# Loading the first weights piece and the table of columns from ScalarE's DMA queue

## The chip, the cores and the metric

One Trainium2 chip, all eight of its cores. Each core runs the same program on its own 256 of the 2048 tokens; nothing passes between the cores. The metric is the time of one execution on the device in microseconds, that of the slowest core. A profiled execution gives a trace of every core; its span runs from the first to the last instruction.

## The reference

One decoder layer in float32: x is normalised by its root mean square and projected to the columns of three head groups, whose results are normalised, joined, projected and added to x; a gated feed-forward network of width 2816 follows.

```
proj = rms_norm(x) @ w_in                     # 2048 x 1024 by 1024 x 1792
attn = sliding_window_attention(q, k, v)      # window 128, 8 query heads, 2 key/value heads
conv = b * conv3(c * h)                       # causal, width 3, 256 channels
memo = cross_attention(q_m, rms_norm(mem) @ w_mem_kv)   # 4 heads, 256 memory rows
x = x + concat(rms_norm(attn), rms_norm(conv), rms_norm(memo)) @ w_out
x = x + (silu(xn @ w_gate) * (xn @ w_up)) @ w_down
```

## The kernel before

**Tiling.** A core holds its tokens as two slots of 128 rows (slots 1 and 2) and the 128 rows before them (slot 0, the halo), needed for the window and the convolution. All weights are laid out by the host as 46 pieces of 128 partitions by 2048 columns (1 MB). Every piece goes through a buffer of four raw slots. ScalarE writes its high part (the value rounded to the matmul's format) and VectorE its low part (the rest); TensorE then forms each product in three passes, high by high, high by low and low by high (lines 154 to 156). The activations are split in the same way, after TensorE has turned them with an identity matrix (line 382) and VectorE has multiplied them by the gains of the norm.

**The order.** Every engine runs a list written out by hand, and waits on semaphores. Nothing is planned at run time. SyncE issues all loads in one list (lines 347 to 364): identity, first half of slot 1's x, the table of columns, quarter 0 of piece 0, second half of slot 1's x, quarters 1 to 3 of piece 0, slot 2's x, piece 1, slot 0's x, piece 2, the two tiles of mem, pieces 3 to 5, the masks, and the other pieces. From piece 4 on a load waits until the piece four before it has been split.

**The start, by engine.** The first two pieces are the k, v and memory-query columns, for the two halves of the 1024 rows of the contraction. Piece 0 is loaded and split in four quarters of 512 columns, each a chunk of 128 contraction rows. The steps that the change touches are these:

- TensorE: warm-up matmuls, `turn_x(1)` in two halves, products of slot 1 with quarters 0 and 1 (`project_a(0, 1, range(0, 2))`), `turn_x(2)`, products of slot 1 with quarters 2 and 3, products of slot 2 with all of piece 0 (`project_a(0, 2)`), `turn_x(0)`, and so on (lines 668 to 681). Each chunk of slot 1's products waits for that quarter's low part.
- ScalarE: load of its table of functions (line 944), a wait for the columns, high part of quarter 0 (line 780), high part of the first half of slot 1 (line 786), quarters 1 to 3, slot 2's first half, slot 1's second half, squares of slot 1, the four quarters of piece 1 (lines 944 to 954).
- VectorE: gains of slot 1's first half (line 1102), low part of quarter 0 (line 1090), of slot 1's first half (line 1109), of quarters 1 to 3, then the gains of slot 2's first half and slot 1's second half, and their low parts (lines 1273 to 1283).
- GpSimd waits for the columns (line 1426) before its small preparations.

Of the kernel before, what the change touches and what calls it, by code (L numbers as in the profile page):

```python
# [66 lines left out]
CHUNK = PIECE // 4  # L67
# [177 lines left out]
def build(nc, d, out):  # L245
    with ExitStack() as ctx:
# [3 lines left out]
        m = memory(nc, ctx)  # L250
# [8 lines left out]
        s = Parts()  # L259
# [49 lines left out]
        def wait_split(engine, i):  # L309

            engine.wait_ge(s.low_ready, highs_after(i))
# [14 lines left out]
        with nc.Block() as block:  # L326
            @block.sync
            def _(sp):
                def load(i):
                    if i >= RAW_SLOTS:  # L330

                        wait_split(sp, i - RAW_SLOTS)
                    sp.dma_start(m.raw[:, i % RAW_SLOTS, :], d["pieces"][i]).then_inc(s.raw_in[i % RAW_SLOTS], 16)

                def load_first_x(half):
                    part = slice(half * D // 2, (half + 1) * D // 2)
                    sp.dma_start(m.y[:, 0, part], d["x"][1][:, part]).then_inc(s.first_x_in[half], 16)

                def load_x(slot):
                    to = m.halo[:, :] if slot == 0 else m.y[:, slot - 1, :]  # L340
                    sp.dma_start(to, d["x"][slot]).then_inc(s.x_in[slot], 16)

                def load_first(c):
                    part = slice(c * CHUNK, (c + 1) * CHUNK)
                    sp.dma_start(m.raw[:, 0, part], d["pieces"][0][:, part]).then_inc(s.first_in[c], 16)  # L345

                sp.dma_start(m.ident[:, :], d["ident"]).then_inc(s.ident_in, 16)
                load_first_x(0)
                sp.dma_start(m.cols[:, :], d["cols"]).then_inc(s.cols_in, 16)
                load_first(0)  # L350
                load_first_x(1)
                for c in range(1, 4):
                    load_first(c)
                load_x(2)
                load(1)
                load_x(0)
                load(2)
                for i in range(MT):
                    sp.dma_start(m.mem[:, i, :], d["mem"][i]).then_inc(s.mem_in[i], 16)
                for i in range(3, 6):  # L360
                    load(i)
                sp.dma_start(m.mask[:, :, :, :], d["masks"]).then_inc(s.mask_in, 16)
                for i in range(6, PIECES):
                    load(i)
                for t in range(T):
                    for n in range(2):
                        sp.wait_ge(s.y_final, 2 * t + n + 1)
                        cols_n = slice(n * BANK, (n + 1) * BANK)
                        sp.dma_start(out[t][:, cols_n], m.y[:, t, cols_n]).then_inc(s.stored, 16)
                sp.wait_ge(s.stored, 16 * 2 * T)  # L370
# [392 lines left out]
            def _(act):  # L763
# [172 lines left out]
                def high_hidden(p, t):  # L936
                    use = U[f"hT{p}{t}"]
                    use.wait_full(act)
                    if p >= 2 and t == 0:
                        wait_used(act, down_piece(p - 2))  # L940
                    act.activation(m.hh[:, p % 2, :, own(t)], use[:, 0:2 * P].rearrange("p (c q) -> p c q", c=2),  # L941
                                   ACT.Copy).then_inc(s.hh_ready, 1)

                act.preload_act_table_set(ACT_SET)
                act.wait_ge(s.cols_in, 16)
                high_chunk(0, 0)
# [585 lines left out]
```

## Time and profile before

| | us |
|---|---|
| median of 3 runs | 324.58 |
| the runs | 324.18, 324.58, 341.37 |
| profiled execution, its time | 323.54 |
| its span on the slowest core (core 5) | 321.7 |
| spans of the eight cores | 319.8 to 321.7 |
| busy on core 5: TensorE, weight load, VectorE, ScalarE, GpSimd | 305.9, 246.6, 184.2, 170.9, 18.2 |

The time of the execution lies 1.84 us over the span of its slowest core. TensorE is busy for 95% of the span. All DMAs but 18 packets run on one queue, SyncE's, which moves 53.58 MB. The engines' names in the rows: PE is TensorE (PEld its weight load), ACT ScalarE, DVE VectorE, POOL GpSimd, SPq the issues of SyncE's queue. A timeline row has the start and the duration in us, the engine, the line, the operation, output and inputs, and in brackets the idle time before it with what ended it. A tile is named by its first user: slots 1 and 2 are in `x_then_y`, the turned x times the gains in `mem_kv`, and slot 0 in `halo_rows`.

### The profile page before, as it was taken

What the parts mean: (1) busy time and instruction counts of PE and PEld (TensorE: products, weight loads), DVE (VectorE), ACT (ScalarE), POOL (GpSimd) and SP (SyncE); (2) the same over time, 40 slices, a digit from 0 to 9 for tenths busy, and PEclk for the clock granted to TensorE, in tenths of its full rate; (3) what the DMA queues carried; (4) which work ended last, traced back from release to release, by engine and by line L of the source; (5) the groups of instructions that cost most, each with busy time, mean ns of one, the idle gap of its engine ahead of it and who ended that gap; (6) DMA issues with size and microseconds to landing.
All of it is one profiled execution on the core that took longest, in us unless ns stands there. A gap on an engine that the chain in (4) does not pass through costs nothing.

```text
span 321.7 us, 3956 instructions; the slowest of 8 cores (319.8 to 321.7 us)
## 1 busy us (share of the span) xinstructions
PE 305.9 (95%) x1505; PEld 246.6 (77%) x1505; DVE 184.2 (57%) x238; ACT 170.9 (53%) x269; POOL 18.2 (6%) x67
## 2 busy tenths in 40 slices
PE   6799999999678999999999999999999999999996
PEld 5578887898364788788888888888888888888884
DVE  0495894986938638946454544536455364454513
ACT  1388769898298855574425344353352534425310
POOL 1001312011021110000000000000000000000000
PEclk9999999999979999999999999999999999999999
DMA  6999994541130333338645546455463544630003
GB/s 78 334 304 334 336 344 131 201 175 58 72 132 19 125 120 131 132 130 269 249 136 197 195 141 231 152 176 217 141 252 132 209 182 152 238 133 0 2 0 130
DMA packets 8946, 53.82 MB, mean 167 GB/s; under 512 B 1120, under 2 KB 1248, under 8 KB 3040
## 3 DMA queue, kind: packets, MB, share of 16 engines
q1 hardware_dynamic: 8928, 53.58, 48.4%
q8 instruction: 12, 0.20, 0.2%
q14 instruction: 6, 0.05, 0.0%
HBM read 52.52 MB, written 1.05 MB: 167 GB/s over the span
## 4 chain that ended last, share of the span: by engine, by line
PE 76%; DVE 10%; ACT 6%; DMA 3%; issue 2%; SPq 2%; POOL 1%; DVEq 0%; ACTq 0%
PE bank L154 24%; PE bank L156 23%; PE bank L155 23%; DVE weights_low L1085 4%; DMA x_then_y<-in_x 3%; PE bank L382 2%; DVE probs L1175 2%; ACT probs L895 2%; PE bank L645 1%; DVE row_max L1180 1%; ACT weights_high L771 1%; SPq L345 1%; ACT probs_turned L906 1%; ACT probs L887 1%; PE bank L566 1%
## 5 line engine op out<-in xcount | busy, mean ns | idle before, releaser
L1085 DVE TENSOR_TENSOR weights_low<-weights_raw,weights_high 128x2048 fp32r<-128x2048 f32 x44 | 100.9, 2294 | 66.3 <-ACT weights_high L771 66.3
L771 ACT ACTIVATE weights_high<-weights_raw 128x2048 fp32r<-128x2048 f32 x44 | 84.0, 1911 | 31.7 <-PE bank L156 31.7
L154 PE MATMUL bank<-weights_high,y_high 128*128 128x512 f32 x176 | 70.5, 401 | 0.0
L156 PE MATMUL bank<-weights_high,y_low 128*128 128x512 f32 x176 | 69.5, 395 | 0.0
L155 PE MATMUL bank<-weights_low,y_high 128*128 128x512 f32 x176 | 69.5, 395 | 0.0
L156 PEld LDWEIGHTS bank<-weights_high,y_low 128*128 128x128 f32 x176 | 33.0, 187 | 8.1
L154 PEld LDWEIGHTS bank<-weights_high,y_high 128*128 128x128 f32 x176 | 33.0, 188 | 7.8 <-issue 0.3
L155 PEld LDWEIGHTS bank<-weights_low,y_high 128*128 128x128 f32 x176 | 33.0, 188 | 7.5
L154 PE MATMUL bank<-weights_high,hid_high 128*128 128x512 f32 x88 | 35.7, 406 | 0.0
L155 PE MATMUL bank<-weights_low,hid_high 128*128 128x512 f32 x88 | 34.7, 395 | 0.0
L156 PE MATMUL bank<-weights_high,hid_low 128*128 128x512 f32 x88 | 34.7, 395 | 0.0
L941 ACT ACTIVATE hid_high<-bank 128x256 fp32r<-128x256 f32 x22 | 8.4, 386 | 38.0 <-PE bank L645 38.0
L934 ACT ACTIVATE silu_gate<-bank,rstd_y 128x256 f32<-128x256 f32 x22 | 10.4, 475 | 31.2 <-PE bank L156 31.2
L1264 DVE SCALAR_TENSOR_TENSOR hidden<-bank,rstd_y,silu_gate 128x256 f32<-128x256 f32 x22 | 10.6, 481 | 17.4 <-ACT silu_gate L934 17.4
L1270 DVE TENSOR_TENSOR hid_low<-bank,hid_high 128x256 fp32r<-128x256 f32 x22 | 9.2, 422 | 18.8 <-ACT hid_high L941 18.7
L156 PEld LDWEIGHTS bank<-weights_high,hid_low 128*128 128x128 f32 x88 | 16.5, 187 | 4.0
L155 PEld LDWEIGHTS bank<-weights_low,hid_high 128*128 128x128 f32 x88 | 16.6, 188 | 3.5
L154 PEld LDWEIGHTS bank<-weights_high,hid_high 128*128 128x128 f32 x88 | 16.5, 188 | 3.5
L154 PE MATMUL bank<-weights_high,mix_high 128*128 128x512 f32 x32 | 13.9, 436 | 2.9 <-DVE mix_low L1245 2.9
L154 PE MATMUL bank<-weights_high,x_high 128*128 128x512 f32 (+1 forms) x40 | 15.9, 398 | 0.3 <-DVE x_low L1109 0.3
L156 PE MATMUL bank<-weights_high,x_low 128*128 128x512 f32 (+1 forms) x40 | 15.3, 383 | 0.0
L155 PE MATMUL bank<-weights_low,x_high 128*128 128x512 f32 (+1 forms) x40 | 15.3, 383 | 0.0
(199 smaller groups left out, 418.3 us busy)
## 6 DMA issues: line engine op xcount, KB each, us to landing
weights_raw<-in_pieces SPq DMA_DIRECT2D x45, 1024.0 KB, 5.3
mask<-in_masks SPq DMA_DIRECT2D x1, 1536.0 KB, 17.8
weights_raw<-in_pieces SPq DMA_DIRECT2D x4, 256.0 KB, 7.6
mem_rows<-in_mem SPq DMA_DIRECT2D x2, 512.0 KB, 16.3
out<-x_then_y SPq DMA_DIRECT2D x4, 256.0 KB, 2.1
x_then_y<-in_x SPq DMA_DIRECT2D x2, 256.0 KB, 6.1
x_then_y<-in_x SPq DMA_DIRECT2D x1, 512.0 KB, 8.8
halo_rows<-in_x SPq DMA_DIRECT2D x1, 512.0 KB, 12.0
```

The source lines that it names most:

```text
L154: pe.matmul(out, sh, mh, start=start, stop=False)
L155: pe.matmul(out, sh, ml, start=False, stop=False)
L156: return pe.matmul(out, sl, mh, start=False, stop=stop)
L382: last = pe.transpose(use[:, c * P:(c + 1) * P], of[:, (at + c) * P:(at + c + 1) * P], m.ident[:, :])
L771: act.activation(weights(m.wh, i), m.raw[:, i % RAW_SLOTS, :], ACT.Copy).then_inc(s.high_ready, 1)
L895: last = act.activation(m.pr[:, h + n, 0:KEYS], m.pr[:, h + n, 0:KEYS], ACT.Copy, scale=m.rr[:, h + n:h + n + 1])
L934: act.activation(m.sg[:, t, :], use[:, 0:2 * P], ACT.Silu, scale=m.r["y"][:, t:t + 1]).then_inc(s.silu_ready, 1)
L941: act.activation(m.hh[:, p % 2, :, own(t)], use[:, 0:2 * P].rearrange("p (c q) -> p c q", c=2), ACT.Copy).then_inc(s.hh_ready, 1)
L1085: dve.tensor_tensor(weights(m.wl, i), m.raw[:, i % RAW_SLOTS, :], weights(m.wh, i), ALU.subtract).then_inc(s.low_ready, 1)
L1175: last = dve.scalar_tensor_tensor(out=m.pr[:, h + n, 0:KEYS].rearrange("p (b k) -> p b k", b=2), in0=use[:, n * KEYS:(n + 1) * KEYS].rearr ...
L1264: dve.scalar_tensor_tensor(out=m.hid[:, t, :], in0=use[:, 2 * P:BANK], scalar=m.r["y"][:, t:t + 1], in1=m.sg[:, t, :], op0=ALU.mult, op1=A ...
L1270: dve.tensor_tensor(m.hl[:, p % 2, :, own(t)], use[:, 0:2 * P].rearrange("p (c q) -> p c q", c=2), m.hh[:, p % 2, :, own(t)], ALU.subtract ...
```

## The change

The five loads, of the quarters of piece 0 and of the table of columns, leave SyncE's list. ScalarE issues them at the head of its own list, ahead of the load of its table: quarter 0, the columns, quarters 1 to 3. Their targets and semaphores stay the same, and so does every wait. SyncE's list is now identity, slot 1's x in two halves, slot 2's x, piece 1 and the rest as before.

```diff
--- before.py
+++ after.py
@@ -340,17 +340,9 @@
                     to = m.halo[:, :] if slot == 0 else m.y[:, slot - 1, :]
                     sp.dma_start(to, d["x"][slot]).then_inc(s.x_in[slot], 16)
 
-                def load_first(c):
-                    part = slice(c * CHUNK, (c + 1) * CHUNK)
-                    sp.dma_start(m.raw[:, 0, part], d["pieces"][0][:, part]).then_inc(s.first_in[c], 16)
-
                 sp.dma_start(m.ident[:, :], d["ident"]).then_inc(s.ident_in, 16)
                 load_first_x(0)
-                sp.dma_start(m.cols[:, :], d["cols"]).then_inc(s.cols_in, 16)
-                load_first(0)
                 load_first_x(1)
-                for c in range(1, 4):
-                    load_first(c)
                 load_x(2)
                 load(1)
                 load_x(0)
@@ -941,6 +933,14 @@
                     act.activation(m.hh[:, p % 2, :, own(t)], use[:, 0:2 * P].rearrange("p (c q) -> p c q", c=2),
                                    ACT.Copy).then_inc(s.hh_ready, 1)
 
+                def load_first(c):
+                    part = slice(c * CHUNK, (c + 1) * CHUNK)
+                    act.dma_start(m.raw[:, 0, part], d["pieces"][0][:, part]).then_inc(s.first_in[c], 16)
+
+                load_first(0)
+                act.dma_start(m.cols[:, :], d["cols"]).then_inc(s.cols_in, 16)
+                for c in range(1, 4):
+                    load_first(c)
                 act.preload_act_table_set(ACT_SET)
                 act.wait_ge(s.cols_in, 16)
                 high_chunk(0, 0)
```

## Rows read from the trace of the kernel before

**Rows 1.** Waits of TensorE on core 5: total us, times, longest us.

```profile
PE bank L382 <- DMA x_then_y<-in_x: 4.5, 3, 2.7
```

**Rows 2.** Chain of waits of core 5 in order: start, us, what.

```profile
5.98 8.84 DMA x_then_y<-in_x
15.93 0.70 DVE mem_kv L1102
16.66 0.64 ACT x_high L786
17.32 0.70 DVE x_low L1109
```

**Rows 3.** Cores: span, mean granted clock of TensorE.

```profile
core 0: 319.8 us, clock 0.995
core 3: 320.9 us, clock 0.989
core 5: 321.7 us, clock 0.995
```

**Rows 4.** Timelines of cores 0, 3, 5: the first product of slot 2.

```profile
16.06 0.50 PE L154 MATMUL bank<-weights_high,x_high 128*128 128x512 f32 x1 [0.33 <-DVE x_low L1109]
17.20 0.50 PE L154 MATMUL bank<-weights_high,x_high 128*128 128x512 f32 x1 [0.34 <-DVE x_low L1109]
18.07 0.50 PE L154 MATMUL bank<-weights_high,x_high 128*128 128x512 f32 x1 [0.33 <-DVE x_low L1109]
```

**Rows 5.** Timeline of SyncE's issues, core 5: start, us, instruction.

```profile
1.15 0.42 SPq L337 DMA_DIRECT2D x_then_y<-in_x  x1
3.03 2.90 SPq L345 DMA_DIRECT2D weights_raw<-in_pieces  x3
5.98 0.54 SPq L341 DMA_DIRECT2D x_then_y<-in_x  x1
6.55 0.78 SPq L333 DMA_DIRECT2D weights_raw<-in_pieces  x1
```

**Rows 6.** DMA issues: quarter 3, piece 1, mem; last, us to landing.

```profile
weights_raw<-in_pieces SPq DMA_DIRECT2D x1, 256.0 KB, 7.4
weights_raw<-in_pieces SPq DMA_DIRECT2D x1, 1024.0 KB, 11.2
mem_rows<-in_mem SPq DMA_DIRECT2D x2, 512.0 KB, 16.3
```

**Rows 7.** Timeline of core 5, ScalarE and TensorE: start, us, instruction, idle before.

```profile
0.72 1.28 ACT L944 ACT_TABLE_LOAD   x1 [0.72 <-PEq L1525]
9.50 0.63 ACT L780 ACTIVATE weights_high<-weights_raw 128x512 fp32r<-128x512 f32 x1 [7.50 <-DMA weights_raw<-in_pieces]
10.15 1.12 PE L382 MATMUL bank<-ident,x_then_y 128*128 128x128 f32 x4 [2.66 <-DMA x_then_y<-in_x]
11.78 0.77 PE L154 MATMUL bank<-weights_high,x_high 128*128 128x512 f32 x1
12.24 0.63 ACT L780 ACTIVATE weights_high<-weights_raw 128x512 fp32r<-128x512 f32 x1 [0.15 <-DMA weights_raw<-in_pieces]
14.87 1.47 PE L382 MATMUL bank<-ident,x_then_y 128*128 128x128 f32 x8 [0.18 <-DMA x_then_y<-in_x]
```

**Rows 8.** Busy time by stretch, core 5 twice, core 0; last, DMA share, GB/s.

```profile
6.00:7.00 1.00, 1.00 (x5) 1.00 (x6) 0.00 (x0) 0.00 (x0) 0.20 (x2) 1.00 0.75 81
9.00:10.00 1.00, 0.00 (x0) 0.00 (x0) 0.00 (x0) 0.50 (x1) 0.00 (x0) 1.00 1.06 408
6.00:7.00 1.00, 0.00 (x0) 0.00 (x0) 0.00 (x0) 0.00 (x0) 0.00 (x0) 1.00 1.01 376
```

**Rows 9.** DMA packets, whole span; queues while another ran, core 3, 29.10 to 30.01.

```profile
DMA packets 8946, 53.82 MB, mean 167 GB/s; under 512 B 1120, under 2 KB 1248, under 8 KB 3040
q1 hardware_dynamic: 45, 0.30, 96.6%
q8 instruction: 1, 0.02, 6.2%
```

## Prediction

> **What bounds the kernel now.** I read four views. The list of what TensorE waited for comes first: at the start it waits 4.5 us in three places for the rows of x [rows 1]. The chain of waits says which of them reaches the end: slot 2's x (512 KB, below x2), issued at 5.98 us, lands 8.84 us later, at 14.82; TensorE turns it, VectorE multiplies by the gains (15.93), ScalarE takes the high part (16.66), VectorE the low part (17.32) [rows 2], and at 18.07 the first product of slot 2 starts [rows 4]. I call that moment T. Spans and T of three cores show what T is worth: 319.8 - 16.06 = 303.7, 320.9 - 17.20 = 303.7, 321.7 - 18.07 = 303.6 [rows 3, 4]. The cores differ by 2.0 us in T and the rest is a constant, so **a microsecond of T is a microsecond of the kernel**, either way, and the slowest core decides. Everything else is the question when T comes.
>
> **The issues.** Five of SyncE's go to ScalarE: four quarters of piece 0 (f0 to f3, 256 KB each) and the columns (27.5 KB). One of SyncE's first issues took 0.42 us, but the last three quarters 2.90 us together, so x2 could be issued only at 5.98 and piece 1 at 6.55 [rows 5]. With five fewer ahead, the halves of x1 (the first at 1.15, as now), x2 and piece 1 follow each other at 0.42 us: x2 at about 2.0, some 4 us earlier, piece 1 at 2.4, and the loads behind it (x0, piece 2, mem, piece 3) earlier too. On ScalarE the five come ahead of the table load: 5 x 0.42 = 2.1 us (SyncE's row, as none shows ScalarE issuing; at the 2.90 / 3 of the slow ones 4.8 us), so the load of 1.28 us, which began at 0.72, ends near 4.1 (6.8) instead of 2.0. ScalarE then sat 7.50 us until 9.50 for f0 [rows 7]; that wait hides all of it, with 2.7 us to spare at the worst. Were it gone, 2.1 us would be added. Cost of the issues: nothing.
>
> **The transfers.** Earlier issue helps only where the engines had nothing to move. On this core they were 75% busy from 6 to 7 us at 81 GB/s and full from 9 to 10 at 408 GB/s [rows 8]. So the order in which the engines serve the bytes counts, and that is what changes. A packet is one partition's row: the packets of 8 KB and more are 8946 - 3040 = 5906, and 45 pieces and the mask with 128 rows each make 5888 of them [rows 9]. A second queue gets no engines of its own: while a packet of another queue ran, it took 6.2%, one engine of 16, and the weights' queue 96.6% [rows 9]. I therefore reckon that an engine with rows in both rings alternates, one row of each. A load of 128 rows puts eight on every engine, so loads pair off by number of rows, not bytes: identity with f0, x1a with the columns, x1b with f1, x2 with f2, and **f3 with piece 1**, whose rows are four times as long.
>
> Bytes moved until each load is complete, before against after: x1b 860 KB, then 1116 KB: 0.6 us later at 408 GB/s. x2 2140 KB, then 1884 KB: 0.6 us earlier. f3 1628 KB, then all of identity, x1, x2, piece 0, columns and piece 1, 3164 KB, which is where piece 1 ends in either kernel.
>
> The Trainium skill (DMA: Bandwidth & Descriptors, "Issuing engines are not separate DMA queues") says that the queues interleave on the same engines and a second issuer saves sequencer time alone. The 96.6% and 6.2% agree; by it the change would be worth nothing, my first rival.
>
> **What x2 gives.** TensorE found itself waiting only 0.18 us for x2 when it came to turn it [rows 7]: ahead of it stand x1b's transposes (10.15) and the products of quarters 0 and 1 (from 11.78), in order. An earlier x2 gains at most 0.2 us there, and x1b 0.6 us later takes it back: T by this path about 18.07 + 0.6 - 0.2 = 18.5.
>
> **What f3 costs.** Before, f3 was issued at 4.80 (inside the 3.03 row) and landed 7.4 us later, at 12.2; ScalarE took it at 12.24, after 0.15 us of waiting [rows 6, 7]. That was 5.8 us ahead of T, harmless. But ScalarE and VectorE run in order: behind quarter 3's high part on ScalarE stand the high parts of x2 and x1b, x1's squares and piece 1; behind its low part on VectorE the gains of x2. From f3: 0.66 us for the high part (0.63 and handing over), 0.7 for the low part (as the other 128x512 steps [rows 2]), then 18.07 - 15.93 = 2.14 us from the start of the gains to T. So T is at least f3 + 3.5. The wait that x2 had moves to f3.
>
> When f3 lands has no row, so bounds: not before x2's old place, 14.82, if the rings share by bytes (1.09 MB of x against 1.05 MB on the other); at the latest with piece 1, issued at 6.55, landed 11.2 us later, at 17.75 [rows 5, 6]. T lies between 18.3 and 21.3. I take a value nearer the second, since pairing by rows gives it, less a head start: SyncE's ring is dry between its first issues and some rows of f0 pass alone. Eight rows of piece 1 took 17.75 - 14.82 = 2.9 us; two or three of them are 1.0 us. So f3 at 16.75, T at 20.2.
>
> **Further back.** Piece 4 waits for piece 0's split and is issued some 4 us later; mem, issued before it, landed 16.3 us after its issue, near 25 us [rows 6], so the backlog covers it. If that cover went, piece 4 would be next to be late.
>
> **Sum**, against the profiled execution (span 321.7, time 323.54): issues 0, f3 +2.1, of which x2's gain and x1b's loss are covered: 325.65. That execution lies 1.04 us under the median of the runs shown and 0.64 under the lowest; I add 0.8 and forecast **326.4**.
>
> **Rivals.**
> 1. *Nothing moves.* The rings share so that f3 keeps about x2's old place: T = 18.3 to 18.5, 323.54 + 0.4 + 0.8 = 324.7. For it: both rings hold nearly the same bytes. Against: a packet of another queue holds its engine for itself [rows 9], so turns are not bytes. The Trainium skill (same page, "Queues, rings and completion order") says that an engine drains a whole packet, typically 9 to 17 descriptors, before it turns to another ring. No row here shows such a packet of many rows; by it whole loads would take turns, and with ScalarE's ring first f3 would pass ahead of piece 1. Chance 0.22.
> 2. *Faster.* The first microseconds are the loss: core 0 moved 376 GB/s from 6 to 7 us where core 5 moved 81 [rows 8]. If two rings fill that stretch, core 5 starts like core 0, T 16.1 to 17.2 as on cores 0 and 3 [rows 4]: 0.9 to 2.0 us less, 323.0 (322.4 to 323.5), if f3 isn't late. For it: 75% busy at 81 GB/s is no bandwidth limit of the engines. Against: they were busy, each on a slow row, not empty. Chance 0.15.
> 3. *Clearly slower.* Rows stay slow as from 6 to 7 us until the other core's quarters are done, and these now end with piece 1 there: another 3 us on the slowest core, T near 23, 329.5. It decides where 81 GB/s lasts past 10 us. Chance 0.06.
> 4. *The change doesn't do what it says*: ScalarE issues only after the table load, 1.3 us later. Then f3 surely ends with piece 1: 327.5. Chance 0.02.
>
> **The numbers.** My forecast has 0.55: 325.2 to 327.7 (f3 from 15.5 to 17.75, 0.2 us for the step to the median). The range 323.2 to 328.0 takes in rivals 1 and 4 and part of 2, and leaves out about 0.14. Two per cent, about what a measurement here can tell from no change, is 6.5 us; no case reaches it. What is left for causes not thought of: faster 0.02, slower 0.04, within 0.94.
>
> **What would show it.** Right: x2 issued near 2 us and TensorE no longer waiting for it; f3 landing within 2 us of piece 1; ScalarE idle before quarter 3's high part for microseconds; T near 20 on the slowest core and span minus T still 303.6. Wrong: f3 landed by 13 us, which overturns the row-by-row turns, or x1a and f0 landing 2 us earlier on the slow cores, which is rival 2; or span minus T no longer constant.

## The result and the profile after

The changed kernel takes 330.41 us (median; 329.94 to 361.18), the kernel before 324.58 beside it: a ratio of 1.0169 (95% interval 1.0138 to 1.0199). The forecast was 326.4, with a range up to 328.0, and the time lies outside it. The direction was right; the loss is 5.5 to 5.8 us where 1.8 was forecast. Each kernel has some executions in which the cores of one die or of both run at a lower clock and some per cent longer; the ratios leave them out, the medians and the highest times do not.

The profiled execution of the changed kernel took 330.37 us. The cores and the head of its page, of which the row PEclk (TensorE's granted clock, in tenths) belongs to core 7:

```profile
core 0: 324.3 us, clock 0.995
core 1: 328.5 us, clock 0.983
core 3: 324.8 us, clock 0.993
core 7: 328.6 us, clock 0.979
...
PEclk9969999999978999999999999999999999999999
```

Before, the slowest core had 321.7 us [rows 3]; core 7 is now 6.9 us above that, and even the best core, 0, is 4.5 us above its old 319.8. The third slice of the clock, 16 to 25 us, is down to six tenths.

The chain of waits of core 7 in order of time (start, us, what) answers to [rows 2]:

```profile
2.60 16.61 DMA weights_raw<-in_pieces
19.23 0.64 ACT weights_high L772
...
20.50 0.69 DVE mem_kv L1102
21.22 0.64 ACT x_high L778
21.88 0.70 DVE x_low L1109
...
22.63 0.80 PE bank L154
23.42 0.43 PE bank L155
...
25.93 0.23 PE bank L155
```

In place of the load of x2 stands a load of weights: quarter 3 (f3), issued at 2.60, landed at 19.21. Everything behind it is the sequence that the prediction laid out: high part, gains, high and low part of x, and T at 22.63, which is f3 + 3.4. The DMA issues under way between 2.6 and 2.7 us (KB, us to landing) show whom f3 came with:

```profile
weights_raw<-in_pieces SPq DMA_DIRECT2D x1, 1024.0 KB, 16.4
weights_raw<-in_pieces ACTq DMA_DIRECT2D x1, 256.0 KB, 16.6
```

The first is piece 1, issued at 2.56: a quarter of its size, f3 landed 0.2 us after it. The timeline of core 7 (start, us, instruction, idle time before it and what ended that), ScalarE first, then SyncE's issues, then TensorE:

```profile
0.72 0.41 ACTq L938 DMA_DIRECT2D weights_raw<-in_pieces  x1
1.16 0.45 ACTq L941 DMA_DIRECT2D cols<-in_cols  x1
1.64 3.06 ACTq L938 DMA_DIRECT2D weights_raw<-in_pieces  x3
4.72 1.28 ACT L944 ACT_TABLE_LOAD   x1 [4.72 <-issue]
8.17 0.63 ACT L772 ACTIVATE weights_high<-weights_raw 128x512 fp32r<-128x512 f32 x1 [2.17 <-DMA cols<-in_cols]
14.87 0.63 ACT L772 ACTIVATE weights_high<-weights_raw 128x512 fp32r<-128x512 f32 x1 [3.87 <-DMA weights_raw<-in_pieces]
19.23 0.63 ACT L772 ACTIVATE weights_high<-weights_raw 128x512 fp32r<-128x512 f32 x1 [3.73 <-DMA weights_raw<-in_pieces]
...
2.09 0.43 SPq L341 DMA_DIRECT2D x_then_y<-in_x  x1
2.56 2.10 SPq L333 DMA_DIRECT2D weights_raw<-in_pieces  x1
...
13.80 1.09 PE L374 MATMUL bank<-ident,x_then_y 128*128 128x128 f32 x8 [0.49 <-DMA x_then_y<-in_x]
16.28 0.50 PE L154 MATMUL bank<-weights_high,x_high 128*128 128x512 f32 x1 [1.38 <-DVE weights_low L1090]
20.64 0.80 PE L154 MATMUL bank<-weights_high,x_high 128*128 128x512 f32 x1 [3.39 <-DVE weights_low L1090]
22.63 0.80 PE L154 MATMUL bank<-weights_high,x_high 128*128 128x512 f32 x1 [0.34 <-DVE x_low L1109]
24.07 0.63 PE L154 MATMUL bank<-weights_high,x_high 128*128 128x512 f32 x1
25.76 0.40 PE L155 MATMUL bank<-weights_low,x_high 128*128 128x512 f32 x1
```

ScalarE waits 3.87 us for quarter 2 and 3.73 for quarter 3, and TensorE, which needs their low parts, 1.38 and 3.39. Behind the second wait a first product takes 0.80 us where it took 0.50 [rows 4], and later ones 0.63 until about 25.6 us, then 0.40. Busy time by stretch on core 7 (stretch, length, busy time of PE, PEld, DVE, ACT and POOL, granted clock, DMA share, GB/s) says why:

```profile
17.00:20.60 3.60, 0.25 (x2) 0.00 (x0) 0.71 (x2) 0.63 (x1) 0.00 (x0) 0.76 0.96 287
20.60:23.00 2.40, 2.02 (x4) 1.21 (x5) 2.30 (x4) 1.78 (x3) 0.00 (x0) 0.50 0.93 295
23.00:25.60 2.60, 2.60 (x7) 2.04 (x7) 2.28 (x5) 2.57 (x6) 0.00 (x0) 0.50 1.00 351
25.60:28.00 2.40, 2.40 (x15) 2.05 (x15) 2.12 (x4) 1.67 (x4) 0.00 (x0) 0.97 1.09 369
...
104.00:106.60 2.60, 2.11 (x7) 1.18 (x5) 1.30 (x5) 2.60 (x4) 0.00 (x0) 0.54 0.00 0
```

While TensorE waits for f3 the clock falls to its lower level, 1.2 GHz, and it is back at 2.4 GHz only near 25.6 us. The products set behind T one by one against those of core 5 before: seven of them follow each other at 0.43 us instead of 0.23, which makes 1.4 us by the eighth product, and that distance then stays to within 0.05 us for 55 us. A second stretch at half clock, the last row, adds 0.46, and what lies behind the last product 0.44, which no row explains: **span minus T is 305.95, 2.3 us more than 303.6** [rows 3, 4]. With T itself 22.63 - 18.07 = 4.56 later, 4.56 + 2.3 = 6.9 us is the whole difference of the spans.

### The profile page after: what moved, and what is told of

It is laid out like the page before. It is cut to its first block, busy times and chain, and to the rows that moved or that the text cites. A ratio compares the mean times of both kernels' runs of the same rounds, so it can differ in the third digit from the quotient of the medians.

```text
span 328.6 us, 3956 instructions; the slowest of 8 cores (324.3 to 328.6 us)
## 1 busy us (share of the span) xinstructions
PE 308.7 (94%) x1505; PEld 247.6 (75%) x1505; DVE 184.3 (56%) x238; ACT 170.9 (52%) x269; POOL 18.3 (6%) x67
## 4 chain that ended last, share of the span: by engine, by line
PE 75%; DVE 10%; ACT 6%; DMA 5%; issue 2%; POOL 1%; ACTq 1%; DVEq 0%
PE bank L154 23%; PE bank L156 23%; PE bank L155 23%; DMA weights_raw<-in_pieces 5%; DVE weights_low L1085 4%; DVE probs L1175 2%; ACT probs L887 1%; PE bank L374 1%; PE bank L637 1%; DVE row_max L1180 1%; ACT weights_high L763 1%; PE bank L531 1%; ACT probs_turned L898 1%; ACT probs L879 1%; PE bank L558 1%
## 5 line engine op out<-in xcount | busy, mean ns | idle before, releaser
L926 ACT ACTIVATE silu_gate<-bank,rstd_y 128x256 f32<-128x256 f32 x22 | 10.4, 474 | 31.2 <-PE bank L156 31.2
L154 PE MATMUL bank<-weights_high,x_high 128*128 128x512 f32 (+1 forms) x40 | 16.8, 421 | 5.3 <-DVE weights_low L1090 4.8
L1264 DVE SCALAR_TENSOR_TENSOR hidden<-bank,rstd_y,silu_gate 128x256 f32<-128x256 f32 x22 | 10.6, 481 | 17.4 <-ACT silu_gate L926 17.4
L1270 DVE TENSOR_TENSOR hid_low<-bank,hid_high 128x256 fp32r<-128x256 f32 x22 | 9.2, 422 | 18.8 <-ACT hid_high L933 18.7
L156 PEld LDWEIGHTS bank<-weights_high,hid_low 128*128 128x128 f32 x88 | 16.5, 187 | 4.0
L155 PEld LDWEIGHTS bank<-weights_low,hid_high 128*128 128x128 f32 x88 | 16.6, 188 | 3.5
L154 PEld LDWEIGHTS bank<-weights_high,hid_high 128*128 128x128 f32 x88 | 16.5, 188 | 3.5
L155 PE MATMUL bank<-weights_low,x_high 128*128 128x512 f32 (+1 forms) x40 | 15.6, 391 | 0.0
L156 PE MATMUL bank<-weights_high,x_low 128*128 128x512 f32 (+1 forms) x40 | 15.6, 390 | 0.0
## 6 DMA issues: line engine op xcount, KB each, us to landing
mask<-in_masks SPq DMA_DIRECT2D x1, 1536.0 KB, 14.3
halo_rows<-in_x SPq DMA_DIRECT2D x1, 512.0 KB, 16.3
```

Source lines behind the costliest of these rows:

```text
L154: pe.matmul(out, sh, mh, start=start, stop=False)
L155: pe.matmul(out, sh, ml, start=False, stop=False)
L156: return pe.matmul(out, sl, mh, start=False, stop=stop)
L926: act.activation(m.sg[:, t, :], use[:, 0:2 * P], ACT.Silu, scale=m.r["y"][:, t:t + 1]).then_inc(s.silu_ready, 1)
L1264: dve.scalar_tensor_tensor(out=m.hid[:, t, :], in0=use[:, 2 * P:BANK], scalar=m.r["y"][:, t:t + 1], in1=m.sg[:, t, :], op0=ALU.mult, op1=A ...
L1270: dve.tensor_tensor(m.hl[:, p % 2, :, own(t)], use[:, 0:2 * P].rearrange("p (c q) -> p c q", c=2), m.hh[:, p % 2, :, own(t)], ALU.subtract ...
```

## The experiments

The theory, call it A: an engine that has rows in both rings takes them in turn, one by one, so f3 ends with whatever 128-row load stands beside it, and its landing goes with the size of that load's rows. The rivals: B, a second queue or the issues on ScalarE cost something as such; C, the turns are as in A, but what lands late is due to the loads behind piece 1, which now start sooner. Beside these stood the question of what the half clock is worth.

**The columns back on SyncE's queue, the quarters left on ScalarE's.** 128 rows fewer stand in the second ring, so f3 should fall beside x1b (2 KB rows) instead of piece 1 (8 KB rows).

```diff
  load_first_x(0)
+ sp.dma_start(m.cols[:, :], d["cols"]).then_inc(s.cols_in, 16)
  load_first_x(1)
...
- act.dma_start(m.cols[:, :], d["cols"]).then_inc(s.cols_in, 16)
```

> The changed kernel, but the table of columns goes back to SyncE's queue, between the two halves of x1; the four quarters stay on ScalarE's. Theory A (an engine with rows in both rings takes one row of each in turn, so loads pair off by their number of rows): quarters now pair with identity, x1a, the columns and x1b; quarter 3 lands with x1b, by 13 us, nothing of piece 1 beside it; TensorE waits under 1 us for quarter 3, T (first product of slot 2) 17.5 to 18.8 on the slowest core, span minus T 303.7, time 324 to 325.5, ratio 0.998 to 1.004. Theory B (a second queue slows the start as such, whatever is paired with what): quarter 3 still lands after 16 us, time 327 to 331.

Measured: 326.73 us, ratio 1.0066 (1.0040 to 1.0091). f3 landed between 10.4 and 14.7 us; half of the engines had their rows of it by 9.1 to 11.6 us on the cores, and those of x1b by 8.7 to 11.1, though its last row came up to 2.8 us after x1b's (core 2: 14.7 against 11.9). In the profiled execution, whose 324.86 us are the lowest of this kernel, core 2 is the slowest (323.1 us). There the timeline shows TensorE waiting for x2 again and ScalarE free long before:

```profile
14.73 0.63 ACT L773 ACTIVATE weights_high<-weights_raw 128x512 fp32r<-128x512 f32 x1 [2.42 <-DMA weights_raw<-in_pieces]
...
16.48 1.10 PE L375 MATMUL bank<-ident,x_then_y 128*128 128x128 f32 x8 [0.67 <-DMA x_then_y<-in_x]
19.31 0.50 PE L154 MATMUL bank<-weights_high,x_high 128*128 128x512 f32 x1 [0.34 <-DVE x_low L1109]
```

T is 17.0 to 19.31 and span minus T 303.65 to 304.14 on all cores. Which queue a table of 27.5 KB stands in makes 3.3 of the 5.5 us by the ratios (1.0169 against 1.0066), and B, with four of the five issues still on ScalarE, can own at most the rest. The expected 324 to 325.5 was missed by 1.2, probably because sooner quarters hold up the loads of x: x1b lands 1.8 us later than before the change in the mean of the cores (11.3 against 9.5), and x2, unchanged in the mean, at 16.1 and 16.43 on the two cores with the latest quarters.

**Piece 1 held until f3 has landed; the table of columns as in the changed kernel.**

```diff
  load_x(2)
+ sp.wait_ge(s.first_in[3], 16)
  load(1)
```

> The changed kernel, but SyncE issues piece 1 (and all behind it) only when quarter 3 has landed. Theory A: quarter 3 has no long rows beside it and lands with x2 or just behind, 14 to 15 us; T 18 to 19 by that path; piece 1 is issued near 15 and lands 19 to 20, about when ScalarE comes to it; 324.5 to 326.5. Theory B: quarter 3 still after 16 us, piece 1 after 21, time over 330.

Measured: 327.54 us, ratio 1.0100 (1.0079 to 1.0121). With piece 1 out of the way f3 landed at 11.6 to 13.8 us, and T came at 16.0 to 18.78, about as before the change. The time didn't follow (324.5 to 326.5 was expected): everything behind the hold is late. On core 0, the slowest (326.0 us):

```profile
18.78 0.50 PE L154 MATMUL bank<-weights_high,x_high 128*128 128x512 f32 x1 [0.34 <-DVE x_low L1110]
...
22.54 1.09 PE L375 MATMUL bank<-ident,halo_rows 128*128 128x128 f32 x8 [0.69 <-DMA halo_rows<-in_x]
```

TensorE now waits for the halo rows, 0.3 to 1.9 us on five of the cores, and span minus T is 305.3 to 307.4. So T can be had back with all quarters and the columns on ScalarE's queue (against B), at the price of the backlog.

**Another load beside f3: the halo rows (4 KB a row) ahead of piece 1, or the masks (12 KB a row).** The same bytes follow, in another order; under A the size of the rows sets f3's landing.

```diff
  load_x(2)
+ load_x(0)
  load(1)
```

```diff
  load_x(2)
+ sp.dma_start(m.mask[:, :, :, :], d["masks"]).then_inc(s.mask_in, 16)
  load(1)
```

> The changed kernel, but slot 0's x (rows of 4 KB) is issued ahead of piece 1 (rows of 8 KB). Theory A: quarter 3 pairs with rows half as long, lands about half of piece 1's own time earlier, near 16.5 us on the slowest core instead of 19.2, T near 20, time 326 to 328.5. Theory B: no change against the changed kernel, 329.5 to 331.

> The changed kernel, but the masks (128 rows of 12 KB) are issued ahead of piece 1 (rows of 8 KB). Theory A (row by row): quarter 3 pairs with rows half as long again and lands with the masks, 2 to 3 us later than with piece 1: 20 to 22 us on the slowest core; T 23.5 to 25.5, the clock falls behind the longer wait (span minus T 305.5 to 307), time 331.5 to 334. With rows of 4, 8 and 12 KB beside quarter 3 the landing should then climb in about equal steps. Theory B (the second queue costs the same whatever is beside it): quarter 3 at 17 to 19.2 us as in the changed kernel, time 330 to 331.

Measured: 328.86 us, ratio 1.0148 (1.0113 to 1.0183), with the halo rows first, where f3 landed 0.3 to 2.1 us after them; 332.77 us, ratio 1.0257 (1.0221 to 1.0293), with the masks first, where f3 landed 0.2 to 2.4 us after the masks (18.7 to 22.1 against 18.2 to 21.7) and piece 1 only at 21.4 to 25.3. With the halo rows first the expected time, 326 to 328.5, was just missed, and the interval overlaps the change's 1.0138 to 1.0199: what the order does there is read from f3's landing, not from the time. ScalarE's wait for f3 in the timeline, on the slowest core of each (core 0 with the halo rows first, core 4 with the masks first):

```profile
18.38 0.63 ACT L772 ACTIVATE weights_high<-weights_raw 128x512 fp32r<-128x512 f32 x1 [4.62 <-DMA weights_raw<-in_pieces]
```

```profile
22.14 0.63 ACT L772 ACTIVATE weights_high<-weights_raw 128x512 fp32r<-128x512 f32 x1 [6.60 <-DMA weights_raw<-in_pieces]
```

Put in order, the mean landing of f3 over eight cores by the rows beside it:

| beside f3 | row | f3 lands, us |
|---|---|---|
| nothing (piece 1 held) | - | 12.7 |
| halo rows first | 4 KB | 16.6 |
| piece 1 (the change) | 8 KB | 17.9 |
| masks first | 12 KB | 20.3 |

Each row is one profile, and in the first all that stands behind piece 1 was held too; four profiles of the change's order of loads, as told below, lie at 17.7 to 18.2. The quarter, its queue and its place in that queue are the same in all four rows. That is A, and B has no account of it. The queues' packets tell the same of the changed kernel (core 7, 13 to 15 us: queue, packets, MB, share of 16 engines; q10 is ScalarE's):

```profile
q1 hardware_dynamic: 73, 0.46, 82.0%
q10 hardware_dynamic: 63, 0.12, 16.7%
```

By number the two are nearly even, by bytes one to four. These counts alone would fit an engine that takes whole loads in turn as well, its eight rows of one and then its eight of the other. Core 2 settles that. There f2 had landed by 13.08 us, and by the trace's semaphore records the first engine finished its rows of piece 1 at 14.58 and of f3 at 15.20. In between, with no engine through with either load, both queues moved about as many packets (the same view, 13.08 to 14.58 us):

```profile
q1 hardware_dynamic: 60, 0.44, 77.8%
q10 hardware_dynamic: 61, 0.12, 26.2%
```

By 14.58 us at least 99 of f3's 128 rows had started. If whole loads took turns, f3 would either have been done first or hardly have begun.

**Only what stands behind piece 1 held until f3 has landed.** C says that f3 and piece 1 then land sooner, still together.

```diff
  load(1)
+ sp.wait_ge(s.first_in[3], 16)
  load_x(0)
```

> The changed kernel, but SyncE issues what comes behind piece 1 (slot 0's x, piece 2, mem, piece 3) only when quarter 3 has landed. Theory C (piece 1 and quarter 3 are later than before because engines that are ahead already move the next loads, which the early issue put into their rings, while the slow ones still have quarter 3): quarter 3 and piece 1 land by 17.8 us on every core, T at most 21.4, though slot 0's x is late afterwards. Without C: quarter 3 still lands at 18.5 to 19.5 us on one of the cores or more. In both cases quarter 3 lands with piece 1.

Measured: 328.10 us, ratio 1.0108 (1.0059 to 1.0157). f3 landed at 15.8 to 17.8, piece 1 at 15.6 to 17.6, in step on every core, and piece 1 no later than before the change, where two profiles have it at 15.6 to 17.8 and 15.9 to 18.5. In the changed kernel they came at 17.0 to 19.2 and 16.8 to 19.0. In the mean of eight cores ScalarE took f3 up at 16.5 us here and at 17.7 to 18.2 in four profiles of the change's order of loads (two of the change, two of the kernel below that keeps TensorE at work). So C holds beside A: by these profiles more than a microsecond of f3's delay is due to the loads behind piece 1. That engines which are through with their rows of piece 1 go on to the halo rows and piece 2, and so take from those that aren't, is my reading of it. The records of the changed kernel show the first half: on core 7 the first engine had all its halo rows at 14.8 us, 4.4 us before f3 had landed on the last. The held kernel has one profile, single cores of the others overlap with it (15.6 to 19.8), and no run shows that the slow engines lose by it. The latest T came 1.4 us sooner (21.19 against 22.63), but the interval of the time still touches the change's, and span minus T is up to 306.4, as later pieces are late in turn: on core 1 the chain of waits goes on through a piece issued at 21.0 that took 14.3 us.

**TensorE kept at work.** To the changed kernel I added products of a constant 128x128 tile in a bank that nothing reads, 5 ahead of quarter 2's products, 10 ahead of quarter 3's and 3 ahead of slot 2's.

```diff
+ keep_busy(5)
  project_a(0, 1, range(2, 3))
+ keep_busy(10)
  project_a(0, 1, range(3, 4))
+ keep_busy(3)
  project_a(0, 2)
```

> The changed kernel, and TensorE runs 5, 10 and 3 products of a constant tile (into a bank not yet in use) ahead of its waits for quarter 2, quarter 3 and slot 2's x. If the waits cost a lowered clock behind them (span minus T is 306.0 on the slowest core of the changed kernel, 303.7 before): T stays within 0.5 us of 22.6, span minus T falls to 303.7 to 304.3, time 328 to 329. If span minus T grew for another reason: it stays at 306 and the time at 330 or above.

Measured: ratio 1.0144 (1.0103 to 1.0185), the lowest 328.41. Core 7 in the stretches shown for the changed kernel:

```profile
17.00:20.60 3.60, 2.72 (x23) 2.44 (x21) 0.38 (x1) 0.63 (x1) 0.00 (x0) 1.00 0.97 262
20.60:23.00 2.40, 1.68 (x10) 1.36 (x10) 2.30 (x5) 1.46 (x3) 0.00 (x0) 1.00 1.00 353
23.00:25.60 2.60, 2.60 (x11) 2.13 (x12) 2.28 (x4) 2.57 (x6) 0.00 (x0) 1.00 0.97 318
```

The clock stays at its full level, T comes at up to 22.95, no sooner than without the products, and span minus T is back at 303.7 to 304.1 on all cores. As that interval overlapped the change's, both ran once more in one set of runs:

> The changed kernel unchanged, beside the next one on the same chip: 329.5 to 331, quarter 3 with piece 1 at 17 to 19.5 us, granted clock below 1.00 behind the wait on most cores, span minus T 305 to 307 there.

> The changed kernel with the 18 products of a constant tile in TensorE's waits, for more runs than the first time. If the lowered clock is a cost of its own: 1.5 to 2.5 us under the changed kernel of the same call, clock 1.00 from 17 to 26 us, span minus T 303.7 to 304.2. If not: equal or slower.

Measured: 330.31 us for the change, ratio 1.0169 (1.0145 to 1.0192), and with the products 1.0123 (1.0098 to 1.0148); the executions that the ratios use took 328.1 to 329.2 us with the products and 329.8 to 330.5 without. T was as late with them (21.5 us in the mean of the cores against 21.6), so the half clock is worth about 1.5 us of the time (0.0046 of 324.6).

**Only the small loads moved.** From the kernel before: the identity and the columns on ScalarE's queue, or the columns alone, and all quarters on SyncE's.

```diff
- sp.dma_start(m.ident[:, :], d["ident"]).then_inc(s.ident_in, 16)
- sp.dma_start(m.cols[:, :], d["cols"]).then_inc(s.cols_in, 16)
...
+ act.dma_start(m.ident[:, :], d["ident"]).then_inc(s.ident_in, 16)
+ act.dma_start(m.cols[:, :], d["cols"]).then_inc(s.cols_in, 16)
```

> The kernel before, but only the two small loads, the identity (64 KB) and the columns (27.5 KB), go to ScalarE's queue; x and the weights keep SyncE's and their order. Theory A: nothing that is needed early is paired with longer rows, x1a is issued 0.4 us earlier; all landings as before or up to 0.4 us earlier; 323.8 to 325.0, ratio 0.998 to 1.001. Theory B: x1b and x2 land over 1 us later, 326 or more.

> The kernel before, but only the table of columns goes to ScalarE's queue (the identity stays first on SyncE's). Theory A: as with the two small loads, nothing needed early is paired with longer rows; 323.3 to 324.8, within 0.3% of the kernel before. It tells whether the gain of 0.2% with both small loads moved comes from the columns or from x1a being first on SyncE's queue (then this one is equal to the kernel before).

Measured: 323.47 us, ratio 0.9977 (0.9957 to 0.9996), with both, which is 0.2% under the kernel before and well under the changed one; 324.18, ratio 0.9984 (0.9964 to 1.0003), with the columns alone, no difference that can be told. T was 14.9 to 17.4 and 14.9 to 17.9. A second queue used for two small loads costs nothing that can be measured, and with the landings above B falls as the cause of the delay. One more profile of the kernel before, with its time of 323.82 us, shows how far the starting point itself goes:

> The kernel before once more, for a second look at its landings. Theory A's bound for quarter 3 was piece 1's landing before, 17.75 us: if that moves by over 1 us between executions, the 19.2 us of the changed kernel is within what one execution can differ; if it lies at 16.5 to 17.8 us on all cores again, the changed kernel makes piece 1 itself later on its slowest core.

Piece 1 landed at 15.9 to 18.5 us here, against 15.6 to 17.8 the first time. So its place on the slowest core moves by 0.7 us between two executions, and of the 1.3 us between 17.75 and the 19.0 of the changed kernel only a part need be the change's. T went up to 18.33 with span minus T at 303.69 on that core, but core 3, with T at 15.98, had 305.32, and core 4 a stretch at half clock near 16 us. The constant holds on the slowest core, and not on every core. On core 3, where T came first, two later waits of TensorE account for 1.3 of its 1.6 us: 0.65 us at 42.65 for GpSimd and 0.40 us at 57.45 for VectorE, behind which the distance to core 5 of the first profile grows by 0.8 and 0.5.

## Why the prediction was wrong, point by point

- **"A microsecond of T is a microsecond of the kernel": failed, upward.** Cores 0 and 3 of the change kept their old constant (303.9 and 304.05), the other six had 305.2 to 306.9. On the three cores of [rows 4] TensorE had waited 0.3 us ahead of T, so their agreement couldn't show what a wait of 3 us does. The half clock was no term of the sum at all: 1.4 us behind T and 0.46 later on core 7, 2.3 with the unexplained 0.44 at the end, and about 1.5 us of the time.
- **f3's landing, the mis-sized term.** The pairing was right: f3 ended with piece 1 or shortly after it on every core, and the experiments show that it is turns by rows. The value was not: 16.75 was taken and 17.75 put as the latest; it landed at 17.0 to 19.2, and on five of eight cores above that latest. Two parts of the step failed. The "head start" of 1.0 us doesn't exist: f3 landed 0.2 us after piece 1 on seven of eight cores (1.1 on core 4), and 0.2 to 1.9 us after it when the change ran again. And the upper bound borrowed piece 1's landing from the kernel before, 17.75, on the ground that as many bytes go ahead of it; but the loads behind it were issued sooner too, and piece 1 itself came at up to 19.0. With those loads held, it came at 17.6 at the latest. And one profile was too little for a bound: the second profile of the kernel before has piece 1 at up to 18.5. On core 7, f3 at 19.21 instead of 16.75 is 2.5 us of T, which with the 2.3 of span minus T is the 4.8 us between the forecast of the span's growth, 2.1, and the 6.9 measured.
- **f3 + 3.5: right.** 22.63 - 19.21 = 3.4.
- **The issues: right.** x2 was issued at 2.09, piece 1 at 2.56; ScalarE's issues took 0.41 and 0.45, and 3.06 for the last three, and the table load ended at 6.00, between the two ends given, with 2.17 us of waiting left.
- **x2 and x1b: right in the mean, not core by core.** TensorE waited 0.49 us for x2 and then, after quarter 2's products, had nothing to do before f3. In the mean of the cores x1b landed 0.8 us later and x2 0.5 earlier, where 0.6 was reckoned for each; but x1b moved by -1.1 us on core 7 and +2.0 on core 5. Neither mattered.
- **Piece 4 behind mem's backlog: held** in the change as far as the products show: behind 26 us the distance to the kernel before stays level on core 7. In the two kernels that held loads back it was gone: on their slowest cores the chain of waits goes through a later piece, which took 17.5 us with piece 1 held and 14.3 with the loads behind it held.
- **The rivals.** Nothing moves: fell. By the rule of the Trainium skill named there (DMA: Bandwidth & Descriptors, "Queues, rings and completion order") f3 would have passed ahead of piece 1. Here it landed behind piece 1 on every core, its rows had moved between those of piece 1, and its landing followed the rows beside it (12.7, 16.6, 17.9 and 20.3 us); the measurement decides. Faster: no core's T came under 20.37. The issues behind the table load: it comes after them (L944 at 4.72). Clearly slower came nearest with T near 23 and 329.5, but its mechanism, slow rows until the other core's quarters are done, wasn't needed: piece 1 with the loads behind held came no later than before.

## What to carry to other kernels

When loads are put on a second queue, count rows, not bytes: a load ends with the load that stands beside it in the other ring or a little later (0.2 to 2.8 us in these runs), and a small table of 128 rows in between shifts every pair by one. Of the loads tried here only the identity and the columns moved for nothing, with all quarters left on SyncE's queue. And a new wait on TensorE has to be charged with the half clock that may stand behind it, here 0.2 us for each 512-column product until the clock is back.

## What was not expected of the hardware

- The rows of two queues on one engine take turns so evenly that a 256 KB load issued with a 1024 KB load never landed ahead of it, and on half of the cores in four profiles within 0.25 us behind it (at most 1.9).
- The clock fell behind waits of 3.2 to 4.8 us for quarter 3 (cores 1, 4 and 7), and on cores 2, 5 and 6 behind two waits, 2.8, 1.5 or 1.7 us and then 1.0 us with three products between; on cores 0 and 3, with 1.2 and 1.0 or 0.3 and 1.0, it stayed. Where it fell, the products behind T lost 1.4 to 2.8 us, and nothing later in the kernel gave that back.
- A transfer seems to be delayed by loads issued behind it in its own queue: piece 1, with the same loads ahead of it, landed at 17.0 to 17.6 us in the mean of the cores in four profiles, and at 16.3 in the one with those behind it held.
